# Rows of 448 elements for the gate/up forms, and operands of three products placed at one residue modulo 512 bytes

### What is the reference?

```python
mix = jnp.concatenate([_rms(a), _rms(p), _rms(f)], axis=-1) * mix_g.astype(jnp.float32)
h = h + mix.astype(h.dtype) @ w_out            # 1024 x 1024
v = _rmsnorm(h, norm2_g)
gu = v @ w_gate_up                             # 1024 x 5632
gate, up = gu[..., :D_FF], gu[..., D_FF:]      # D_FF = 2816
return h + (jax.nn.silu(gate) * up) @ w_down   # 2816 x 1024, then the final RMSNorm
```

### What was edited?

The v forms get rows of 448 elements (1792 bytes, 1792 = 3 x 512 + 256) instead of 428 (1712 bytes, 1712 = 3 x 512 + 176); the matmuls still read 428 or 424 columns of a row. Gaps put the start of v_form_hi, v_form_lo, act_hi and act_lo at the same residue modulo 512 bytes as the weight ring, and the start of w_rest at the residue of w_panel and v_hi. Counted from the sizes, with tiles rounded up to 32 bytes, the residues relative to the weight ring were 320 (v_form_hi), 128 (v_form_lo), 384 (act_hi) and 128 (act_lo), each next row of a form 176 further; now they are 0, and each next row of a form is 256 further. w_rest stood 64 bytes off w_panel and v_hi. One of the three activation sums gets a tile of its own, in space that was a gap. The number of matmuls, their shapes, the transfers and the order of all engines stay.

```diff
@@ -1209,6 +1209,7 @@
         stage = sb("stage", [P, NT, D])
+        sb("gap_before_rest", [P, 112])
         w_hi2, w_lo2 = (sb(n, [P, KD - RING, D], F32R) for n in ("w_rest_hi", "w_rest_lo"))
@@ -1546,7 +1547,7 @@
-    HM, SLOTS, AHEAD = max(HALVES), UNIT_RING, 6
+    HM, ROW, SLOTS, AHEAD = max(HALVES), 448, UNIT_RING, 6
@@ -1574,26 +1575,28 @@
         s1, u2, u3, sl = (sb(n, [P, 2, HM]) for n in ("s1", "u2", "u3", "silu"))
-        sb("gap_after_silu", [P, RING * D - 8 * HM])
+        asum3 = sb("act_sum_three", [P, HM])
+        sb("gap_after_silu", [P, RING * D - 9 * HM - 4])
         w_hi, w_lo = (sb(n, [P, SLOTS, UNIT], F32R) for n in ("gu_hi", "gu_lo"))
-        left, right, asum = (sb(n, [P, m, HM]) for n, m in (("act_left", 2), ("act_right", 2), ("act_sums", 3)))
+        left, right, asum = (sb(n, [P, m, HM]) for n, m in (("act_left", 2), ("act_right", 2), ("act_sums", 2)))
         msq, ms, rstd = (sb(n, [P, 4]) for n in ("y_mean_sq", "y_ms", "y_rstd"))
         raw = seam.raw
-        V_FORM, RING_SIZE = FORMS * 4 * HM, SLOTS * UNIT
-        FREED = -(-RING_SIZE // (4 * HM))
+        sb("gap_before_forms", [P, 96])
+        V_FORM, RING_SIZE = FORMS * 4 * ROW, SLOTS * UNIT
+        FREED = -(-RING_SIZE // (4 * ROW))
         with ExitStack() as first:
             early = lambda n, s, d=F32: first.enter_context(nc.sbuf_tensor(n + "_sb", s, d))
-            vf_hi, vf_lo = (early(n, [P, FORMS, 4, HM], F32R) for n in ("v_form_hi", "v_form_lo"))
+            vf_hi, vf_lo = (early(n, [P, FORMS, 4, ROW], F32R) for n in ("v_form_hi", "v_form_lo"))
             v_rest = early("v_rest", [P, 3, 4, HM])
@@
-        sb("gap_after_junk", [P, FREED * 4 * HM - RING_SIZE - D])
+        sb("gap_after_junk", [P, FREED * 4 * ROW - RING_SIZE - D])
         a_hi = sb("act_hi", [P, SLOTS, UNIT], F32R)
         y_tile = sb("y_tiles", [P, 2, D])
-        sb("gap_after_y_tiles", [P, V_FORM - FREED * 4 * HM - RING_SIZE - 2 * D])
+        sb("gap_after_y_tiles", [P, V_FORM - FREED * 4 * ROW - RING_SIZE - 2 * D])
         a_lo = sb("act_lo", [P, SLOTS, UNIT], F32R)
@@ -1741,7 +1744,7 @@
-                               (4, left[:, 1, :]), (5, asum[:, 2, :]), (6, right[:, 1, :])):
+                               (4, left[:, 1, :]), (5, asum3[:, :]), (6, right[:, 1, :])):
@@ -1924,7 +1927,7 @@
-                d, n6, s3 = (asum[:, j, 0:n] for j in range(3))
+                d, n6, s3 = asum[:, 0, 0:n], asum[:, 1, 0:n], asum3[:, 0:n]
```

### Where does the old version spend its time?

How to read it: one execution, slowest core, us unless ns; L and a number is a source line. 1 busy time by engine, 2 the same in 40 slices (tenths; PEclk the granted TensorE clock), 3 DMA queues, 4 the chain that set the end, 5 groups by cost and what they waited for, 6 DMA issues and landing times. The chain is left out here.

```text
span 2523.3 us, 32442 instructions
## 1 busy us (share of the span) xinstructions
PE 2420.1 (96%) x11786; PEld 2151.9 (85%) x11786; DVE 1500.5 (59%) x2280; ACT 871.0 (35%) x1454; POOL 352.5 (14%) x509
## 2 busy tenths in 40 slices
PE   6999999788999899999999999999999999999997
PEld 4887888687888799999999999899999788888886
DVE  4443545546555575556856556755555765686764
ACT  4121211133232343333433333433333333544543
POOL 0110110006344001111111110111111000200101
PEclk9999999887999999999999999999999999999999
DMA  5656862355254546677576665455555776686873
GB/s 179 218 130 169 214 197 63 97 188 181 101 199 163 187 151 221 221 224 201 177 226 214 214 190 162 159 181 178 182 174 166 251 227 192 220 286 219 269 220 135
DMA packets 214569, 476.14 MB, mean 189 GB/s; under 512 B 27089, under 2 KB 64499, under 8 KB 205982
## 3 DMA queue, kind: packets, MB, share of 16 engines
q1 hardware_dynamic: 186813, 342.21, 41.8%
q0 software_dynamic: 27616, 132.11, 17.5%
HBM read 379.12 MB, written 164.31 MB: 215 GB/s over the span
## 5 line engine op out<-in xcount | busy, mean ns | idle before, releaser
L80 PE MATMUL gu_bank<-v_form_hi_sb,gu_hi_sb 128*128 128x428 f32 (+1 forms) x1848 | 661.7, 358 | 18.8 <-DVE gu_lo_sb L1883 7.5
L81 PE MATMUL gu_bank<-v_form_lo_sb,gu_hi_sb 128*128 128x428 f32 (+1 forms) x1848 | 659.5, 357 | 0.0
L82 PE MATMUL gu_bank<-v_form_hi_sb,gu_lo_sb 128*128 128x428 f32 (+1 forms) x1848 | 659.1, 357 | 0.0
L1783 ACT ACTIVATE gu_hi_sb<-unit_raw_sb 128x512 fp32r<-128x512 f32 x462 | 285.9, 628 | 361.7 <-PE gu_bank L82 360.5
L1883 DVE TENSOR_TENSOR gu_lo_sb<-unit_raw_sb,gu_hi_sb 128x512 fp32r<-128x512 f32 x462 | 311.2, 686 | 156.9 <-ACT gu_hi_sb L1783 156.9
L80 PEld LDWEIGHTS gu_bank<-v_form_hi_sb,gu_hi_sb 128*128 128x128 f32 x1848 | 348.2, 188 | 37.8 <-issue 12.8
L82 PEld LDWEIGHTS gu_bank<-v_form_hi_sb,gu_lo_sb 128*128 128x128 f32 x1848 | 348.6, 189 | 11.3
L81 PEld LDWEIGHTS gu_bank<-v_form_lo_sb,gu_hi_sb 128*128 128x128 f32 x1848 | 348.6, 189 | 10.5
L80 PE MATMUL gu_bank<-gu_hi_sb,act_hi_sb 128*128 128x512 f32 x770 | 304.8, 396 | 2.5 <-issue 2.5
L82 PE MATMUL gu_bank<-gu_hi_sb,act_lo_sb 128*128 128x512 f32 x770 | 304.9, 396 | 0.0
L81 PE MATMUL gu_bank<-gu_lo_sb,act_hi_sb 128*128 128x512 f32 x770 | 304.8, 396 | 0.0
(11 more groups left out here) (210 smaller groups left out, 3299.0 us busy)
## 6 DMA issues: line engine op xcount, KB each, us to landing
unit_raw_sb<-gu_sums SPq DMA_DIRECT2D x264, 256.0 KB, 4.1
unit_raw_sb<-w_gu_q SPq DMA_DIRECT2D x198, 256.0 KB, 2.8
gu_sums<-w_gu_q POOLq DMA_DIRECT2D x24, 1408.0 KB, 14.2
unit_raw_sb<-down_sums SPq DMA_DIRECT2D x132, 256.0 KB, 3.5
act_raw_sb<-act_forms SPq DMA_DIRECT2D x154, 192.0 KB, 3.7
unit_raw_sb<-w_down_q SPq DMA_DIRECT2D x99, 256.0 KB, 3.3
act_raw_sb<-act_forms SPq DMA_DIRECT2D x77, 256.0 KB, 4.1
down_sums<-w_down_q POOLq DMA_DIRECT2D x12, 1408.0 KB, 13.3
```

The costliest lines, as they stand in the source:

```text
L80: pe.matmul(out, w[0], x[0], start=first, stop=False, skip_group_check=True)
L81: pe.matmul(out, w[0], x[1], start=False, stop=False, skip_group_check=True)
L82: return pe.matmul(out, w[1], x[0], start=False, stop=last, skip_group_check=True)
L1783: act.activation(w_hi[:, s, :], raw[:, s, :], ACT.Copy).then_inc(w_hi_made, 1)
```

### How long did it take before?

| what | value |
|---|---|
| median of three runs | 2522.96 us |
| span of the profiled execution | 2523.3 us |
| TensorE busy with matmuls / weight loads | 2420.1 us (96%) / 2151.9 us (85%) |
| VectorE / ScalarE / GpSimd busy | 1500.5 us (59%) / 871.0 us (35%) / 352.5 us (14%) |
| mean granted TensorE clock | 0.976 of 2.4 GHz |
| gate/up matmuls | 5544 |
| down matmuls | 2310 |
| output projection matmuls of 512 columns | 960 |

### What was predicted before the run?

The prediction took TensorE as the bound, so only matmul-to-matmul time counts. Down (13 to 30 us) plus gate/up (26 to 59) gave 39 to 89 us, cut to a likeliest 30: 2493 us, range 2440 to 2540.

### Faster or slower?

New time over old: 0.9949, so faster.

The kernel with the change takes 2510.82 us (median of 5 runs, 2507.36 to 2511.61) against 2522.96 us before (median of 5 runs as well, 2516.85 to 2528.02): a ratio of 0.9949, 95% interval 0.9937 to 0.9961. It is 12 us faster, 0.5%. The forecast was 2493 us, 30 us faster, in a range of 2440 to 2540: the time lies in the range and on the forecast side, but the gain is less than half of the one forecast.

A forecast was written before the change was run, and what follows sets the result against it.

The forecast's parts named there:

- term of the down product: Down product: at one residue, 6 to 13 ns less per matmul over 2310 matmuls, 13 to 30 us gained.
- lower DMA share of 0.57: Input projection: its DMA share, 0.57 against 0.67 in gate/up, might explain its pace instead of residues; no size given.
- term of gate/up: Gate/up: the down product's share, 2.4 to 5.5%, of 5544 matmuls of 194.9 ns, 26 to 59 us gained.
- doubt that the forecast raised against gate/up: Gate/up: the weight load takes 188 to 189 ns, close to a matmul's 194 ns, leaving little to gain.
- rival of a collision at equal residues: Operands at one residue collide: 14 ns more on 7854 matmuls, 2633 us; slower by over 0.5% had chance 0.18.

### Why was the prediction right in direction and wrong in size?

**The main cause of the 12 us is the place of two tiles, act_hi and act_lo, against the weight ring.** In the down product the ring's tiles stream through TensorE while the next activations are loaded as weights. Before, act_hi and act_lo lay 384 and 128 bytes off the ring modulo 512 and a matmul of 512 columns followed the last after 233.4 ns; at one residue it follows after 226.7 ns, and 2310 x 6.7 ns = 15 us, inside the 10 to 16 us that the interval of the whole change allows. Moved alone, without rows of 448 and without aligned forms, these two tiles brought the kernel to 2510.25 us (ratio 0.9958, interval 0.9941 to 0.9974; the whole change has 0.9949, 0.9937 to 0.9961); put back alone, they took it to 2522.56 us (0.9999, 0.9990 to 1.0009). It is the distance between the two operands that counts, not where they lie: with the activations' slots stepped by 32 bytes only the slot at distance zero was fast (227.5 ns, the others 230.2 to 233.7); with both operands stepped together all eight slots were alike at 230 ns, and in each the time settled at 226.7 ns about seven matmuls behind the step. What in TensorE or the memory makes the distance count is not shown.

**The term of the down product was right in kind, with an upper end that was too high.** The forecast compared the down product with the input projection, whose operands lie at one residue already, and expected 6 to 13 ns per matmul, 13 to 30 us. Measured were 6.7 ns per matmul, 15.5 us, and 16.9 us from the first to the last one, since seven matmuls near its start had run at 1.2 GHz before and did not after. The lower end was the true one: the forecast scaled the projection's 228 ns by its stretch's mean clock of 0.97 to get 221. But the projection's matmuls of 512 columns come 226.8 ns apart, which the down product now matches to 0.1 ns; the lower mean clock comes of a few matmuls at 1.2 GHz (18 of 1440 came over 300 ns apart, most of them 426 or 427) and is no factor on every matmul. The forecast also asked whether the projection was faster for its lower DMA share of 0.57: the down product has the same pace at 0.74, so that has no part in it.

**The step that failed is the term of gate/up, "the same share (2.4 to 5.5%) of 5544 gate/up matmuls", 26 to 59 us.** It was two thirds of the 39 to 89 us that the forecast cut to 30, and it measured nothing gained: a gate/up matmul took 194.0 ns on average before and 194.2 after. From first to last the product took 3.9 us longer with the change, of which 1.1 us are the matmuls' distances and most of the rest matmuls at 1.2 GHz; with the forms aligned and the activations put back it took 1.3 us longer. Carrying a share over from one product to another took for granted that gate/up paid the same for its placement. It had less to gain: matmuls of 384, 400 and 512 columns that have settled (come at an even pace) lie 13.3 ns over their columns' time, which for 428 columns would be 191.7 ns, and gate/up already took 194.4 on average over its many residues. (Single matmuls of 428 columns behind settled ones of 384 took 192.3.) That is 2.7 ns, or about 10 us on 3696 matmuls, and in the same way 3.2 ns (190.0 for 193.2), or about 6 us, on the 1848 of 424 columns, as an estimate from these rows, and not 5 to 11 ns on all 5544. And of that it got nothing, for its matmuls read 428 and 424 columns, which do not settle even in aligned rows (195.1 and 192.4 ns, 17 and 16 over their columns). Narrower reads in the same aligned rows do: 384 and 400 columns took 173.3 and 180.0 ns. Even a read of 412 columns, which settles, stays 15.0 ns over. So the row length was changed, but the length of the read was not, and in these rows the read decides whether matmuls settle. Narrow reads in the old rows were not run, so it is not shown that alignment helps them; and why exactly 428 and 424 swing from matmul to matmul stays open.

**The doubt that the forecast raised against gate/up led to a low gain there, but for a reason that is wrong.** It held that the load, 188 ns on record, is close to the 194 ns of a matmul and leaves little to gain. The load sets no pace: with 320 columns matmuls came 146.2 ns apart while each load was still on record with 0.19 us. The trace of before shows it as well: matmuls of 256 columns in the input projection come 120 ns apart with loads of 191 ns.

**The rival of a collision at equal residues (2633 us) was rightly doubted.** It rested on the output projection, where w_panel, at the residue of the v tiles that are loaded as its weights, had loads of 202 ns and w_rest, 64 bytes off, of 188. w_rest now stands at the residue of w_panel, and its loads stay at 188 ns while w_panel's stay at 202; from matmul to matmul w_rest even went from 229.1 to 226.9 ns. The 202 ns are a mean over two clock levels: a tenth of the w_panel matmuls come 315 ns or more apart, most of them 427 at 1.2 GHz with loads of about 330, the others 227 with loads of 187 or 188. The trace of before held the answer: w_panel's matmuls came 227 ns apart at the full clock and w_rest's 229, so equal residues were already the faster ones.

The Trainium skill, page TensorE: Matmul & The Clock Gate, section Step-by-step: what each phase is for, says that TensorE reads the streaming operand and the weights over two independent ports, and that "Loading the next tile's weights doesn't steal SBUF read bandwidth from the running matmul." By that the change would have brought nothing. The traces disagree: the place of the weights that are being loaded moved the running matmul of 512 columns by up to 7 ns on average, with the same instructions, bytes and clock. The same page of the Trainium skill, section Back-to-back issue gap, gives 1/2.4 ns per column and 2.5 ns more for a single matmul's gap, 215.8 ns for 512 columns; no run here came below 226 ns on average there.

### What carries over to other kernels?

When TensorE is busy without waits, measure the time from the start of one matmul to the next, at the full clock, and compare it with the columns' time: what lies over it is the most that placement can win (here 20 ns of 233, of which 6.7 went and 13.3 stayed in the best case that was run). Put the moving tile and the weights that are loaded while it runs at one residue modulo 512 bytes, which costs only gaps in memory, and look at the length of the read too, since aligned starts did nothing for reads of 428 columns. Before a gain is carried from one product to another by its share, look at what the other one loses to the same cause.

### What did the runs show of the hardware?

- At aligned residues and the full clock, settled matmuls of float32r with a load each come at columns / 2.4 GHz + 13.3 ns with 384, 400 and 512 columns (173.3, 180.0 and 226.7 ns), which is 32 clock periods of 2.4 GHz over the columns. 412 columns take 186.7 ns, 36 over. The first three are multiples of 16; where the line runs between such widths and 412, 424 or 428 was not measured.
- In the down product distances of 32 to 224 bytes between the moving tile and the weights loaded meanwhile cost 3 to 7 ns of 227; in gate/up with reads of 400 columns a distance of 256 bytes cost nothing.
- A jump in residue of both operands is paid for over several matmuls: with both operands stepped by 32 bytes per unit, the twelve matmuls of a unit swung between 224 and 237 ns for seven, then settled at 226.7, and a unit of four blocks lost about 34 ns in all (the sum of the twelve less 12 x 226.7).
- The span of a weight load on record (187 to 193 ns in these products at the full clock) is not the time between loads: loads came 146 ns apart and overlapped.
